# The low parts of the down units move from VectorE to GpSimd in a mixture-of-experts kernel

**Profiler page.** How to read it: one execution, slowest core, us unless ns; L and a number is a source line. 1 busy time by engine, 2 the same in 40 slices (tenths; PEclk the granted TensorE clock), 3 DMA queues, 4 the chain that set the end, 5 groups by cost and what they waited for, 6 DMA issues and landing times. The chain is left out here.

```text
span 1009.3 us, 12609 instructions
## 1 busy us (share of the span) xinstructions
PE 881.7 (87%) x5145; PEld 716.6 (71%) x5145; DVE 712.8 (71%) x952; ACT 430.7 (43%) x404; POOL 296.6 (29%) x167
## 2 busy tenths in 40 slices
PE   1669999999998998999999997189999999999930
PEld 1168787799996987899996454178887777777720
DVE  2350799999995879863211655869999889888718
ACT  0552332333326504223120122157876776777613
POOL 3031644545540011034330222101343354342010
PEclk9779999999999999999999998589999999999975
DMA  8985655342220013043347114169999999999943
GB/s 275 289 266 173 228 181 194 126 131 85 84 94 33 1 42 126 1 136 130 101 166 268 56 43 192 48 247 318 385 367 360 363 368 345 371 371 354 321 85 134
DMA packets 78437, 198.26 MB, mean 196 GB/s; under 512 B 6876, under 2 KB 39772, under 8 KB 70152
## 3 DMA queue, kind: packets, MB, share of 16 engines
q1 hardware_dynamic: 73147, 182.37, 50.7%
q0 software_dynamic: 5232, 15.08, 6.2%
HBM read 185.21 MB, written 17.00 MB: 200 GB/s over the span
## 5 line engine op out<-in xcount | busy, mean ns | idle before, releaser
L744 POOL TENSOR_TENSOR w_lo<-ring_a,w_hi 128x2048 fp32r<-128x2048 f32 x28 | 129.0, 4606 | 331.4 <-ACT w_hi L907 331.4
L1798 DVE TENSOR_TENSOR slot_c<-ring_a,slot_c 128x2048 fp32r<-128x2048 f32 x72 | 163.8, 2288 | 24.4 <-ACT slot_c L1063 24.2
L1269 PE MATMUL ps<-hm_hi,w_hi 128*128 128x272 f32 x768 | 161.2, 291 | 0.2 <-POOL w_lo L744 0.2
L1269 PE MATMUL ps<-hm_hi,w_lo 128*128 128x272 f32 x768 | 158.0, 288 | 0.0
L1269 PE MATMUL ps<-hm_lo,w_hi 128*128 128x272 f32 x768 | 157.8, 287 | 0.0
L1063 ACT ACTIVATE slot_c<-ring_a 128x2048 fp32r<-128x2048 f32 x72 | 137.3, 1916 | 43.6 <-DMA ring_a<-in_w_gate 27.7
L1642 DVE SCALAR_TENSOR_TENSOR ps<-region_b,rt,ps 128x512 f32<-128x512 f32 x208 | 137.6, 745 | 0.0
L1269 PEld LDWEIGHTS ps<-hm_hi,w_hi 128*128 128x128 f32 x768 | 119.7, 188 | 14.4 <-issue 13.0
L1437 PE MATMUL ps<-slot_c,xgt_hi 128*128 128x512 f32 x384 | 126.9, 400 | 2.1 <-DVE slot_c L1798 1.2
L1269 PEld LDWEIGHTS ps<-hm_lo,w_hi 128*128 128x128 f32 x768 | 120.2, 188 | 0.0
L1269 PEld LDWEIGHTS ps<-hm_hi,w_lo 128*128 128x128 f32 x768 | 119.6, 189 | 0.0
(11 more groups left out here) (323 smaller groups left out, 1387.8 us busy)
## 6 DMA issues: line engine op xcount, KB each, us to landing
ring_a<-in_w_gate SPq DMA_DIRECT2D x32, 1024.0 KB, 8.2
ring_a<-in_w_up SPq DMA_DIRECT2D x32, 1024.0 KB, 8.7
ring_a<-in_w_down SPq DMA_DIRECT2D x32, 1024.0 KB, 6.9
ring_a<-in_w_in SPq DMA_DIRECT2D x24, 1024.0 KB, 6.7
region_c<-in_w_ada SPq DMA_DIRECT2D x16, 1024.0 KB, 7.1
ring_a<-in_w_ada SPq DMA_DIRECT2D x3, 2048.0 KB, 19.2
ring_a<-in_w_conf_o SPq DMA_DIRECT2D x4, 1024.0 KB, 5.3
ring_a<-in_w_lru_o SPq DMA_DIRECT2D x4, 1024.0 KB, 5.4
```

Source lines behind the costliest of these rows:

```text
L744: g.tensor_tensor(w_lo[:, q % 2], raw[split_at[q] % 2], w_hi[:, q % 2].bitcast(F32), ALU.subtract)\
L1269: ins = mm(ps[:, 2 * (n % 2) + h, 0:HALF], w[:, q % 2, k, m * P:(m + 1) * P], x[:, k, h * HALF:(h + 1) * HALF], start=(k == 0 and w is w_h ...
L1798: v.tensor_tensor(lo_slot(n), raw_slot(n), hi_slot(n).bitcast(F32), ALU.subtract).then_inc(unit_lo, 1)
```

**Timings so far.**

| what | value |
|---|---|
| median of the timed runs | 1013.69 us |
| profiled execution, its own time / its span | 1011.49 us / 1009.3 us |
| busy: PE, VectorE, ScalarE, GpSimd | 881.7, 712.8, 430.7, 296.6 us |
| low parts of units, VectorE, L1798 | 72 at a mean of 2288 ns, 24 at 2289 ns |
| low parts of the earlier stages' weights, GpSimd, L744, same shape | 28 at a mean of 4606 ns |
| high parts of units, ScalarE, L1063 | 72 at a mean of 1916 ns, 24 at 1917 ns |
| one expert to the next, by `hidden` in the timeline | 687.38 and 705.74 us: 18.36 us |
| first gate matmul of the expert that starts between them | 692.81 us |

**Task.**

```python
def moe(h, w_router, b_router, w_gate, w_up, w_down):
    ...
    for e in range(N_EXPERTS):       # 16 experts, D_MODEL 1024, D_EXPERT 512, all float32
        ye = (jax.nn.silu(hf @ w_gate[e]) * (hf @ w_up[e])) @ w_down[e]
        out = out + combine[:, e:e + 1] * ye.astype(jnp.float32)
```

**Patch.** GpSimd gets `down_low`, which makes the low part of a down unit, and calls it twice in each turn of its loop, between the gather for a later expert and the store of this one. VectorE's `next_low` passes over the down units, so its `step` makes four low parts in place of six: two ahead of `hidden(e)` (in place of three), and one each behind the row index and at the end. A second semaphore, `down_lo`, counts the down units; SyncE and TensorE wait on the counter that fits the unit.

```diff
+        def low_done(eng, n):
+            kind, e, c = units[n]
+            if kind == "down":
+                eng.wait_ge(down_lo, 2 * e + c + 1)
+            else:
+                eng.wait_ge(unit_lo, 4 * e + 2 * (kind == "up") + c + 1)
...
                 if n >= RAWS:
-                    sp.wait_ge(unit_lo, n - RAWS + 1)
+                    low_done(sp, n - RAWS)
...
+            def down_low(e, c):
+                n = unit_no[("down", e, c)]
+                pool.wait_ge(unit_hi, n + 1)
+                g.tensor_tensor(lo_slot(n), raw_slot(n), hi_slot(n).bitcast(F32), ALU.subtract).then_inc(down_lo, 1)
...
                     gather(e, e % XGS)
                 if e >= XGS:
 
+                    down_low(e - XGS, 0)
+                    down_low(e - XGS, 1)
                     pool.wait_ge(y_act, e - XGS + 1)
                     store(e - XGS, (e - XGS) % 2)
...
                         n = unit_no[(kind, e, c)]
-                        pe.wait_ge(unit_lo, n + 1)
+                        low_done(pe, n)
...
                     n = unit_no[("down", e, c)]
-                    pe.wait_ge(unit_lo, n + 1)
+                    low_done(pe, n)
...
             def next_low():
                 nonlocal behind
+                while behind < len(units) and units[behind][0] == "down":
+                    behind += 1
                 if behind < len(units):
                     unit_low(behind)
                     behind += 1
 
             def step(e):
 
-                next_low()
                 next_low()
                 next_low()
                 hidden(e)
                 if e < NE - 1:
                     rows_low(e + 1)
-                next_low()
                 if e + AHEAD < NE:
                     row_index(e + AHEAD)
-                if e:
-                    next_low()
+                next_low()
                 if e + AHEAD + 1 < NE:
                     row_masks(e + AHEAD + 1, e % 2)
                 hidden_low(e)
-                if e:
-                    next_low()
+                next_low()
```

More of the change, by code:

```diff
@@ L368, in build @@
         unit_lo = sem("unit_lo")
+        down_lo = sem("down_lo")
         unit_used = sem("unit_used")
```

**Estimate beforehand.** TensorE paced the experts before; serialized low parts and masks (19.5 us), `hidden` and `rows_low` (1.8) and GpSimd's late start (about 1) gave 22.3 us per expert, 58 us over 15: 1013.7 + 58, about 1072; predicted 1070, range 1035 to 1092.

**Outcome.** Change in run time: +4.5%.

The changed kernel took 1058.82 us (median of 4 runs, 1056.99 to 1061.64), the kernel before 1014.01 us beside it. The ratio is 1.0446, 95% interval 1.042 to 1.0472: slower by 45 us. The profiled execution took 1056.99 us, its span is 1055.2 us.

A forecast was written before the change was run, and what follows sets the result against it.

The forecast's parts named there:

- 22.3 us per expert: Predicted period of one expert in the changed kernel, 3.9 us more than before, over some 15 experts: 58 us.
- The starting point: Among the experts TensorE sets the pace, busy 74.00 of 74.00 us; 4.6 us per expert off VectorE bring almost nothing.
- the period that the forecast started from: Time per expert in the kernel before, taken as 18.4 us.
- start late behind its store and gather: GpSimd's late start in each expert, claimed to leave about 1 us unused.
- The two engines exclude each other: VectorE and GpSimd operations that both read two SBUF operands run one after the other: 19.5 us where 18.4 are there.
- 9.2 + 9.2 us of low parts and 1.1 us of masks: Per-expert low parts of GpSimd and VectorE, plus masks, run serially: 19.5 us, against 13.7 + 1.1 before.
- The order on VectorE: Gate unit 1's low part ahead of `hidden` ends `hidden` and `rows_low` at 712.3, not 711.2: 1.2 us per expert.

**Why the prediction was right in its direction, and where its account fell short.**

**The direction and about the size were right, for reasons that held in part.** The forecast was 1070 us, from 22.3 us per expert over 15 experts, and the kernel took 1058.82. The 15 experts took 21.67 us each in the profile. The starting point held: TensorE had been full among the experts, so VectorE's relief could give nothing. In the 15 experts it expected 58 us of loss, and they lost 37.9. Over half of that difference is the period that the forecast started from: it took 18.4 us, read from one step, where the mean of the 15 had been 19.14. From that mean its own 22.3 us would have given 47 us. That 22.3 us came so near is in part luck, since it was the sum of both engines' low parts run one after the other, and with no low part held by another an expert still took 20.3 us.

**The main cause of the 45 us is that the low parts that GpSimd makes are waited for.** They take 4.6 us each in place of 2.29, and the refill of the four raw buffers, and with it TensorE, stands behind them. With GpSimd about as busy as in the changed kernel and the two engines still shutting each other out, though less, but with nobody waiting for what GpSimd makes, the kernel was 1.05% slower than before, about 11 us, in place of 4.46%, 45 us. In that run GpSimd worked in pieces of 1.9 us, and VectorE's low parts were held for 10 us in all against 27 in the changed kernel; with pieces of about 2.4 us whose results were waited for, the loss was the full 4.52%. The trace shows the path: two low parts on GpSimd, from 879.76 to 888.97, each of which has to end before an up unit can be loaded; a gate low part on VectorE, held until 888.97; and only then the load of the next down unit. From down load to down load the mean is 22.1 us, where it had been 19.4. The forecast had GpSimd start late behind its store and gather, at 1 us per expert; in the trace it waited for the high parts, 46 us in 15 experts. The 11 us that stay when nobody waits are there without any low part on GpSimd too (1.23%), and TensorE spends about as much waiting for `hidden`, 12.9 us.

**"The two engines exclude each other" was right, and its price was taken too large.** The prediction put nearly the whole sum on it: 9.2 + 9.2 us of low parts and 1.1 us of masks one after the other, 3.9 us per expert with the order. In the changed kernel VectorE's low parts have means of 2639 and 2907 ns instead of 2288. With an operation of the same length that reads one SBUF operand in their place (it leaves the subtraction out), all were at 2.28 us, and the time came down by 14 of 45 us, 4 to 23 by the intervals. With nobody waiting for GpSimd an exclusion of about half the strength cost nothing that could be measured, within about 5 us. So it seems to add to the loss by lengthening a chain in which results are waited for, and not by itself; at full strength this was not tried. The Trainium skill (SBUF — State Buffer, "Who interferes with whom") says that a VectorE instruction with two SBUF inputs contends with a GpSimd instruction that reads SBUF, and that a reduction never does. The traces agree with both: 7.08 us for two subtracts of 2.29 us beside GpSimd, and 2.29 us for a reduction in the midst of a GpSimd operation.

**The order on VectorE was over-priced.** Making the low part of gate unit 1 ahead of `hidden` was to cost 1.2 us per expert, 18 us. Put alone into the kernel before, it cost 0.6%, about 6 us. And undoing it in the changed kernel gave nothing (ratio 1.0467): TensorE then waited 25.5 us for GpSimd's low parts, where it had waited 25.7 us for `hidden`. As the traces read, the two delays overlap, so that each hides the removal of the other.

**The end was missing from the sum.** GpSimd works in program order, and came to the last expert's units only behind the store before it: TensorE waited 7.22 us for them. The stretch from the last `hidden` to the end grew by 10.1 us, of which about 6 are down matmuls that now run behind that `hidden`. With those two units ahead of the store it shrank by 4.

**What adds up and what does not.** In the profiled executions +37.9 us lie in the 15 experts, +10.1 behind them and -2.1 in front. Of the 37.9, 10.2 are nearly the same matmuls at a lower granted clock (a mean of 0.96 in place of 1.00), and 27.7 TensorE's idle time. The causes do not add: with the exclusion between low parts, the changed order and part of the delay at the end taken away together, the kernel was still 2.1%, 22 us, slower than before. About 6 us of that belong to the stand-in operation, which cost as much in the kernel before, for a reason that stays open. How the 34 us that come back when nobody waits for GpSimd divide between TensorE's own wait and the refill of the raw buffers was only read from the trace, not tried apart. With GpSimd operations of the full 4.6 us that nobody waits for, nothing was run.

**What to carry to other kernels.**

Work that moves to a slower engine is priced by who waits for its result, buffer refills among them, and not by the time that it takes from the fast engine. Follow the ring once around (load, high part, low part, buffer free, next load) with the new durations, and compare it with the period; look also at the last turn, where an engine in program order may stand behind something unrelated. Where two engines shut each other out, shorter operations need not help: here, with each of GpSimd's split in two, both engines' low parts took longer in all, and the time stayed. And the period that a forecast starts from is a mean over many steps, not one step.

**What the runs showed of the hardware.**

A VectorE operation of almost no length waits too. In the changed kernel four operations of 128x16 elements, each with one tensor operand in SBUF, took 9.27 us together beside GpSimd's two low parts, and 0.4 us in the kernel before:

```profile
743.81 10.12 POOL L844 TENSOR_TENSOR slot_c<-ring_a,slot_c 128x2048 fp32r<-128x2048 f32 x2 [1.65 <-ACT slot_c L1080]
...
744.78 9.27 DVE L2032 TENSOR_SCALAR region_b<-cnt 128x16 f32<-128x16 f32 x4
```

So one operand in SBUF is no protection for every kind of operation: the reduction was free, these were not. The Trainium skill (SBUF — State Buffer, "Who interferes with whom") lists `tensor_scalar` among the operations that can enter a two-port mode, and so contend, if their operands meet its conditions. That these four did is not shown; their time agrees with it.

The mean of TensorE's granted clock over the 15 experts was 0.96 of full speed (2.4 GHz) where it had been 1.00, and nearly the same matmuls had 10 us more of busy time. TensorE stood idle for 36.4 of 325.0 us, where it had been 8.7 of 287.1. The fall is not spread evenly. A stretch at the lower level (1.2 GHz) stands just behind one of the waits for `hidden`: TensorE was busy for 0.12 us of the two from 692, for 1.48 of the two from 694, and then

```profile
core 0: us, PE busy (x) PEld busy (x) DVE busy (x) ACT busy (x) POOL busy (x), PEclk, DMA share, GB/s
696.00:698.00 2.00, 2.00 (x7) 1.54 (x6) 2.00 (x4) 1.01 (x1) 1.65 (x1) 0.50 0.82 281
```
